# Modulation products in groups, and the expert sums gated and added by GpSimd

**Profile.** One profiled execution on the slowest core, in us unless ns is written; L12 is line 12 of the kernel. 1 busy time (PEld: TensorE's weight loads), 2 busy tenths in 40 slices (PEclk: granted clock), 3 DMA queues, 4 the chain that ended last, 5 costly groups with the idle time before them and its releaser, 6 DMA issues.

```text
span 1942.3 us, 26171 instructions
## 1 busy us (share of the span) xinstructions
PE 1847.8 (95%) x9334; PEld 1489.9 (77%) x9334; DVE 1241.2 (64%) x1459; ACT 1023.4 (53%) x1190; POOL 98.8 (5%) x149
## 2 busy tenths in 40 slices
PE   5999989899999999989989899999999999999996
PEld 3888855687888888887846778788878888888885
DVE  2654455544333332653565588888989898989897
ACT  3633345534222222552345377777777777777774
POOL 0254000000000000023100000000000000000000
PEclk9999999999999999998999789999999999999998
DMA  8321139323323223232237479999999999999996
GB/s 306 125 66 57 44 128 309 128 66 99 97 87 109 66 93 102 87 101 65 79 129 224 147 259 369 336 359 333 365 328 363 333 369 325 371 327 361 334 360 232
DMA packets 213132, 409.77 MB, mean 211 GB/s; under 512 B 13761, under 2 KB 62017, under 8 KB 213057
## 3 DMA queue, kind: packets, MB, share of 16 engines
q1 hardware_dynamic: 213056, 408.75, 60.2%
HBM read 407.65 MB, written 1.05 MB: 210 GB/s over the span
## 4 chain that ended last, share of the span: by engine, by line
PE 84%; DVE 5%; issue 5%; ACT 3%; DMA 2%; POOL 1%; SPq 0%; ACTq 0%; DVEq 0%; PEldq 0%
PE acc L760 34%; PE acc L836 18%; PE acc L1073 9%; PE acc L863 3%; PE acc L896 2%; PE tmp L885 2%; PE tmp L1021 2%; DMA raw<-w_mod 2%; PE acc L1190 2%; PE acc L951 1%; PE acc L973 1%; PE acc L885 1%; PE tmp L754 1%; ACT w_hi L412 1%; DVE w_lo L415 1%
## 5 line engine op out<-in xcount | busy, mean ns | idle before, releaser
L1885 DVE TENSOR_TENSOR w_lo<-e_raw,w_hi 128x2048 fp32r<-128x2048 f32 (+1 forms) x288 | 603.5, 2112 | 99.4 <-ACT w_hi L1415 97.5
L1415 ACT ACTIVATE w_hi<-e_raw 128x2048 fp32r<-128x2048 f32 (+1 forms) x288 | 507.6, 1773 | 155.3 <-PE acc L760 155.2
L760 PE MATMUL acc<-w_hi,hg_hi 128*128 128x512 f32 x704 | 280.6, 399 | 3.8 <-DVE w_lo L1885 2.9
L760 PE MATMUL acc<-w_hi,hg_lo 128*128 128x512 f32 x704 | 275.7, 392 | 0.0
L760 PE MATMUL acc<-w_lo,hg_hi 128*128 128x512 f32 x704 | 275.3, 391 | 0.0
L415 DVE TENSOR_TENSOR w_lo<-raw,w_hi 128x2048 fp32r<-128x2048 f32 (+2 forms) x68 | 152.8, 2263 | 133.9 <-ACT w_hi L412 133.8
L412 ACT ACTIVATE w_hi<-raw 128x2048 fp32r<-128x2048 f32 (+2 forms) x68 | 125.5, 1868 | 81.8 <-PE acc L836 62.5
L760 PEld LDWEIGHTS acc<-w_hi,hg_hi 128*128 128x128 f32 x704 | 132.8, 189 | 33.6 <-DVE w_lo L1885 6.5
L760 PEld LDWEIGHTS acc<-w_hi,hg_lo 128*128 128x128 f32 x704 | 132.7, 188 | 28.4
L760 PEld LDWEIGHTS acc<-w_lo,hg_hi 128*128 128x128 f32 x704 | 132.9, 189 | 26.0
L836 PE MATMUL acc<-w_hi,hT_hi 128*128 128x512 f32 x368 | 145.3, 395 | 5.2 <-DVE hT_lo L2338 5.2
(11 more groups left out here) (345 smaller groups left out, 3012.8 us busy)
## 6 DMA issues: line engine op xcount, KB each, us to landing
e_raw<-moe_w_gate SPq DMA_DIRECT2D x183, 512.0 KB, 5.4
e_raw<-moe_w_up SPq DMA_DIRECT2D x180, 512.0 KB, 5.1
e_raw<-moe_w_down SPq DMA_DIRECT2D x176, 512.0 KB, 6.1
raw<-w_mod SPq DMA_DIRECT2D x96, 512.0 KB, 5.0
raw<-w_in SPq DMA_DIRECT2D x44, 512.0 KB, 4.7
raw<-ffn_w_gate SPq DMA_DIRECT2D x22, 512.0 KB, 4.1
raw<-ffn_w_up SPq DMA_DIRECT2D x22, 512.0 KB, 5.1
raw<-ffn_w_down SPq DMA_DIRECT2D x20, 512.0 KB, 5.0
```

The lines of the kernel that those rows point to most:

```text
L760: mm = nc.tensor.matmul(bank[:, :], st[:, k0 + kk, :], e_moving(wt, q, kk, n0), start=(first and kk == 0 and wt is w_hi and st is st_hi), ...
L1415: ins = nc.scalar.activation(hi, src, ACT.Copy)
L1885: ins = tt(lo, src, hi.bitcast(F32), ALU.subtract)
```

**Old kernel.**

- time, median of 3 (lowest to highest): 1945.51 us (1944.47 to 1946.59)
- the profiled execution: time, span: 1944.4 us, 1942.3 us
- busy: TensorE, VectorE, ScalarE, GpSimd: 1847.8 (95%), 1241.2 (64%), 1023.4 (53%), 98.8 us (5%)
- mean granted TensorE clock: 0.977
- attention loops: about 269 to 362 us and 1000 to 1059 us
- expert loop: from about 1130 to 1922 us
- column step of 8 records, slab half of 8 records: 1.00 us, 1.06 us
- add of one scattered piece by VectorE in the expert loop: 740 ns, 4 per expert
- addition of gated `moe_sum` to x, behind the loop (L1932): 1.23 us, twice
- GpSimd's 128x256 subtraction in the recurrence (L1319): 702 ns

**Task.**

```python
# DEPTH = 2 layers, 256 context + 256 latent tokens, D_MODEL = 1024, all float32
cond, cond_ctx = jax.nn.silu(c), jax.nn.silu(c_ctx)
for l in range(DEPTH):
    mod = [m[:, None, :] for m in jnp.split(cond @ w_mod[l] + b_mod[l], 6, axis=-1)]
    mod_c = jnp.split(cond_ctx @ w_mod[l] + b_mod[l], 6, axis=-1)
    h = modulate(rmsnorm(x, norm_mix[l]), mod[0], mod[1])
    ...   # differential attention, latent attention, HGRN2, all from h @ w_in[l]
    x = x + mod[2] * (jnp.concatenate([oa, ob, og], axis=-1) @ w_out[l])
    h = modulate(rmsnorm(x, norm_ffn[l]), mod[3], mod[4])
    ...   # layer 0: y = swiglu(h, ...); layer 1: y = moe_swiglu(h, ...)
    x = x + mod[5] * y
return rmsnorm(x, norm_final)

def moe_swiglu(h, router, w_gate, w_up, w_down):
    ...   # top 2 of 8 experts, softmax weights -> gates (tokens x experts)
    for e in range(N_EXPERTS):
        out = out + gates[:, e:e + 1] * swiglu(t, w_gate[e], w_up[e], w_down[e])
```

**Patch.** Three things change. First, w_mod chunks of one layer are taken in groups of three to five: the conditioning columns of chunk c stand two columns further left in the 32 wide stationary operand, so that each chunk accumulates into its own two rows of one PSUM bank; ScalarE copies, TensorE turns and VectorE adds once per group. The first group (six slabs) of each layer is multiplied in the preparation ahead of the attention loop, the others are spread over the units. Second, in the expert loop the scatter is split: pieces 0 and 1 behind the fourth slab, 2 and 3 behind the sixth. ScalarE reads each piece with the token's gate as scale, GpSimd multiplies it by the layer's gate row and adds it to x; `moe_sum` is gone. Third, behind the loop the last expert's y is multiplied by the gate row before the scatter, and VectorE adds each of the four pieces to x in one operation. The layer's gate rows are also made earlier in the routing.

```diff
-MOD_BESIDE = [[(0, n, kh) for n in range(MOD_FIRST, MOD_CHUNKS) for kh in range(2)] + [(1, n, kh) for n in range(4) for kh in range(2)],
-              [(1, n, kh) for n in range(4, MOD_CHUNKS) for kh in range(2)]]
-MOD_ORDER = [(0, n) for n in MOD_HEAD] + [(0, n) for n in range(MOD_FIRST, MOD_CHUNKS)] + [(1, n) for n in range(MOD_CHUNKS)]
+MOD_GROUPS = [[[(0, n) for n in range(4, 7)], [(0, n) for n in range(7, 12)], [(1, n) for n in range(4)]],
+              [[(1, n) for n in range(4, 7)], [(1, n) for n in range(7, 12)]]]
+assert MOD_FIRST == 4 and MOD_CHUNKS == 12
+MOD_WIDE = 5
+MOD_ORDER = [(0, n) for n in MOD_HEAD] + [("group", l, g) for l in range(2) for g in range(len(MOD_GROUPS[l]))]
...
+    pick = np.zeros((P, 2 * MOD_WIDE))
+    for j in range(2 * MOD_WIDE):
...
-        scatter_banks = [tmp[2], tmp[3], tmp[1], tmp[0]]
+        scatter_banks = [tmp[2], tmp[3], tmp[2], tmp[3]]
+        last_banks = [tmp[2], tmp[3], tmp[1], tmp[0]]
...
+        def group_halves(l, g):
+
+            return [(ml, mn, c, kh) for c, (ml, mn) in enumerate(MOD_GROUPS[l][g]) for kh in range(2)]
+
+        def group_bank(g):
+            return (tmp[3], acc[3], acc[1])[g]
+
+        def columns_bank(g):
+            return (acc[1], acc[3], acc[1])[g]
+
+        def half_at(l, u):
+
+            return [(g, i) for g in range(1, len(MOD_GROUPS[l])) for i in range(len(group_halves(l, g))) if half_unit(l, g, i) == u]
+
+        def half_unit(l, g, i):
+
+            before = sum(len(group_halves(l, b)) for b in range(1, g))
+            every = sum(len(group_halves(l, b)) for b in range(1, len(MOD_GROUPS[l])))
+            return (before + i) * (len(units(l)) - 2) // every
+
+        def group_end(l, g):
+
+            return half_unit(l, g, len(group_halves(l, g)) - 1) + 1
...
-            def scatter(item, last):
-
-                pe.wait_ge(*(sig("y_last").at() if last else sig("e_y_lo").turn(1, item)))
+            def scatter(item, rs, last):
+
+                pe.wait_ge(*(sig("y_last").at(rs[0] // 2) if last else sig("e_y_lo").turn(1, item)))
                 pe.wait_ge(*sig("e_slot_pick").turn(0, item - 1))
-                pe.wait_ge(*sig("e_add").turn(3, item - 1))
-                pe.wait_ge(*sig("e_rest").turn(LAST, item - 1))
-                for r in range(4):
-                    t, n = divmod(r, 2)
-                    nc.tensor.matmul(scatter_banks[r][:, :], pick_slot[:, t, :], y_hi[:, n * 512:(n + 1) * 512], start=True, stop=False)
-                    nc.tensor.matmul(scatter_banks[r][:, :], pick_slot[:, t, :], y_lo[:, n * 512:(n + 1) * 512], start=False, stop=True)\
+                for r in rs:
+                    n, t = divmod(r, 2)
+                    if last:
+                        pe.wait_ge(*sig("e_share").turn(3, item - 1))
+                    else:
+                        pe.wait_ge(*(sig("e_share").turn(r - 2, item) if r >= 2 else sig("e_share").turn(r + 2, item - 1)))
+                    bank = (last_banks if last else scatter_banks)[r]
+                    nc.tensor.matmul(bank[:, :], pick_slot[:, t, :], y_hi[:, n * 512:(n + 1) * 512], start=True, stop=False)
+                    nc.tensor.matmul(bank[:, :], pick_slot[:, t, :], y_lo[:, n * 512:(n + 1) * 512], start=False, stop=True)\
...
-                    if q == 1:
-                        scatter(item, False)
-                    elif q == 3:
-                        pe.wait_ge(*sig("e_add").turn(3, item))
+                    if q == 3:
+                        scatter(item, (0, 1), False)
+                    elif q == 5:
+                        scatter(item, (2, 3), False)
+                    elif q == 7:
+                        pe.wait_ge(*sig("e_share").turn(2, item))
                         for t in range(2):
-                            mm = nc.tensor.transpose(tmp[0][:, t * P:(t + 1) * P], pick_tok[:, t, :].bitcast(F32), ident)
...
+                o = 2 * (MOD_WIDE - 1 - c)
                 for kk in range(4):
-                    mm = nc.tensor.matmul(bank[32 * kk:32 * kk + 32, :], cond_act[:, 4 * kh + kk, :], view(raw, i, 4, 512)[:, kk, :],
-                                          start=(kh == 0), stop=(kh == 1))
+                    mm = nc.tensor.matmul(bank[32 * kk:32 * kk + 32, :], cond_act[:, 4 * kh + kk, o:o + 32], view(raw, i, 4, 512)[:, kk, :],
+                                          start=(first and kh == 0), stop=(last and kh == 1))
...
+            def mod_columns(key, m, bank):
+
+                pe.wait_ge(*sig("mod_row").at(key))
+                if mod_before(key):
+
+                    pe.wait_ge(*sig("mod_cols").at(mod_before(key)))
                 for k in range(4):
-                    mm = nc.tensor.matmul(bank[:, 2 * k:2 * k + 2], mod_row[:, k * P:(k + 1) * P], c_("pick"), start=True, stop=True)
-                mm.then_inc(*sig("mod_cols_ps").did((l, n)))
+                    mm = nc.tensor.matmul(bank[:, 2 * m * k:2 * m * (k + 1)], mod_row[:, k * P:(k + 1) * P], c_("pick")[:, 0:2 * m], start=True, stop=True)
+                mm.then_inc(*sig("mod_cols_ps").did(key))
+
+            def group_product(l, g, i):
+
+                ml, mn, c, kh = group_halves(l, g)[i]
+                free = sig("mod_cols").at(("group", l, 0)) if g == 2 and i == 0 else None
+                mod_product(ml, mn, kh, group_bank(g), free, c, c == 0, i == len(group_halves(l, g)) - 1)
+
+            def group_columns(l, g):
+                mod_columns(("group", l, g), len(MOD_GROUPS[l][g]), columns_bank(g))
 
...
+                    if s < len(group_halves(l, 0)):
+                        group_product(l, 0, s)
...
-                    if mods_beside(l, u):
-                        ml, mn, kh = mods_beside(l, u)
-                        c = u // 2
-                        if kh and c:
-                            mod_columns(*mods_beside(l, u - 2)[0:2], beside_bank(c - 1))
-                        mod_product(ml, mn, kh, beside_bank(c), sig("mod_cols").at(mods_beside(l, u - 4)[0:2]) if c >= 2 else None)
-                c = len(MOD_BESIDE[l]) // 2 - 1
-                mod_columns(*MOD_BESIDE[l][-1][0:2], beside_bank(c))
+                    if u == 0:
+                        group_columns(l, 0)
+                    for g in range(1, len(MOD_GROUPS[l])):
+                        if u == group_end(l, g) + 1:
+                            group_columns(l, g)
+                    for g, i in half_at(l, u):
+                        group_product(l, g, i)
                 pe.wait_ge(*sig("attended").at((l, len(us) - 1)))
...
+            pool.wait_ge(*sig("gate_all").at((DEPTH - 1, 1, 1)))
             pool.wait_ge(*sig("h_rows").at(3))
-            nc.gpsimd.memset(moe_sum[:, :, :], 0.0).then_inc(*sig("moe_cleared").did())
+            pool.sem_inc(sig("e_shared").sem, sig("e_shared").each())
+
+            def body(item, e):
+                for r in range(4):
+                    n, t = divmod(r, 2)
+                    part = x[:, 2 + t, n * 512:(n + 1) * 512]
+                    pool.wait_ge(*sig("e_share").turn(r, item))
+                    nc.gpsimd.tensor_tensor(shares[:, r, :], shares[:, r, :], gate_row(DEPTH - 1, 1, 0)[:, n * 512:(n + 1) * 512], ALU.mult).then_inc(*sig("e_shared").did(("gated", r)))
+                    pool.wait_ge(*sig("e_shared").turn(("gated", r), item))
+                    nc.gpsimd.tensor_tensor(part, part, shares[:, r, :], ALU.add).then_inc(*sig("e_shared").did(("added", r)))
+
+            experts_loop(pool, body)
 
 
...
+                def share(rs):
+                    act.wait_ge(sig("e_cur").sem, 2 * item)
+                    for r in rs:
+                        act.wait_ge(*sig("e_scatter").turn(r, item))
+                        act.wait_ge(*sig("e_shared").turn(("added", r), item - 1))
+                        nc.scalar.activation(shares[:, r, :], scatter_banks[r][:, :], ACT.Copy, scale=cur[:, 2 + r % 2:3 + r % 2]).then_inc(*sig("e_share").did(r))
...
+                    if j == 1:
+                        share((2, 3))
                     high(4 * j + 6 if j < LAST else UP_SLABS + 3)
                     if j == 0:
+                        share((0, 1))
+                    if j == 1:
                         act.wait_ge(*sig("e_slot_ps").turn(0, item))
-                        nc.scalar.activation(pick_slot[:, :, :], tmp[0][:, 0:2 * P].rearrange("p (t n) -> p t n", t=2), ACT.Copy).then_inc(*sig("e_slot_pick").did(0))
+                        nc.scalar.activation(pick_slot[:, :, :], tmp[2][:, 0:2 * P].rearrange("p (t n) -> p t n", t=2), ACT.Copy).then_inc(*sig("e_slot_pick").did(0))
                 hidden_high(LAST)
...
-            act.wait_ge(*sig("e_used").turn(E_SLABS - 1, end - 1))
             act.wait_ge(*sig("e_scatter").turn(3, end - 1))
             for h in range(2):
-                nc.scalar.activation(y_hi[:, h * 512:(h + 1) * 512], acc[2 + h][:, :], ACT.Copy).then_inc(*sig("y_hi_last").did(h))
+                act.wait_ge(*sig("routed").at(("y_gated", h)))
```

(157 more changed lines are left out.)

22 lines of the change are left out of this document (3 added, 19 removed).

**Estimate beforehand.** Three places had three bounds: TensorE in attention, a nearly always busy TensorE in the experts, the chain behind the last expert. Gains of 10, 0 and 5 us made 15: 1945.5 becomes 1930.5 us, range 1921 to 1940.

**After the run.** Run time stayed within half a per cent, up by 0.33%.

The changed kernel takes 1951.21 us (median of 7 runs, 1949.29 to 1953.24), the kernel before 1944.47 us (median of 7, 1941.68 to 1946.64) beside it. The ratio is 1.0033, with a 95% interval of 1.0023 to 1.0044: slower, by about 6.7 us. The profiled execution has a span of 1947.5 us where that of before had 1942.3, at the same granted clock (0.978 against 0.977).

A forecast was written before the change was run, and what follows sets the result against it.

The forecast's parts named there:

- the one on the expert loop: Expert loop: VectorE loses four adds, ScalarE gains four copies, GpSimd eight operations, none the limit; no change expected.
- the strongest way to a slower kernel: Expert loop: GpSimd stretches w_lo splits, ScalarE's copies delay w_hi; 3 us per expert, 24 in all, 1954 us; slower 0.07.
- The step on attention: Attention in both layers: fewer column steps, six slab halves per layer moved into the preparation; 5 us from each, 10 gained.
- The step on the tail: Behind the last expert: scatter starts 3 us earlier, four pairs becoming single adds save 2.5 us; sum put at 5.

**Why the prediction was wrong.**

The kernel was forecast 15 us faster and became 6.7 us slower. The main cause is GpSimd beside VectorE in the expert loop. There VectorE splits every weight slab: it subtracts the rounded slab from the raw one, both in SBUF, and TensorE can't go on without the rest that this leaves. Such a split takes 2.29 us alone and about 3.04 beside GpSimd's multiplies and adds; over the loop the splits took 647.0 us and not 603.5, TensorE waited for them and for what follows them, and eight experts took 18.3 us more. With GpSimd's operations cut from 512 to 16 columns, and everything else as changed, the splits took 602.7 us, the loop 781.2 us (783.9 before) and the kernel 1929.73 us, 15 us below the kernel before. With the same number of GpSimd operations of 128x512 added to the kernel before, on tiles that nobody uses, the kernel took 1983.85 us, against 1944.70.

Point by point:

- The step that failed is the one on the expert loop. It said that VectorE loses four adds per expert, ScalarE gains four copies and GpSimd eight operations, that "engines that are not the limit get lighter or heavier", and put the loop's change at nothing. It added up each engine's work as if the engines did not touch. Moving four adds of 0.74 us took 3.0 us per expert from VectorE and brought 5.4 back as longer splits, and the loop took 2.3 us per expert more.
- The cost itself had been named, as the strongest way to a slower kernel: longer splits and late roundings by ScalarE, 3 us per expert, 24 in all, at 1954 us. It was 2.3 per expert, 18.3 in all, at 1951.21 us. Slower was given 0.07 because VectorE idled 11 us of 95. That was the wrong test: VectorE was busy 83.45 of 95 us afterwards too, and TensorE waited for it. By the kernel's code a split can start only when ScalarE has rounded the slab, and that only when TensorE has used the slab three before it; this is why idle time in one place need not help in another, an explanation that fits the waits and was not tried by itself. ScalarE's copies, which the same rival also blamed, cost nothing that was seen: with short GpSimd operations and all four copies the loop was 0.3 us per expert shorter than before.
- A hint lay in the trace before. VectorE's whole splits in the recurrence, where GpSimd subtracts, had a mean of 2483 ns, against 2290 in the expert loop (the row stands below this list). GpSimd's price was not worked out either: 702 ns for 128x256 was its time there. A 128x512 operation took 1.3 us alone and 3.2 to 3.4 beside splits, so that eight of them fill 24 us of each expert and meet eight splits.
- The step on attention expected 5 us from each of the two layers, for fewer column steps and for six slabs moved into the preparation. The w_mod groups alone made the kernel 7.2 us faster. The gain came from layer 0 only: its first output product starts at 378.1 to 381.6 us in four kernels with the groups, at 386.4 in two without, 5 to 8 us earlier. From there to layer 1's first output product it is 682.0 to 684.2 us with the groups, and 682.8 and 684.4 without. In layer 1 the changed kernel's score matmuls run from 991.8 to 1039.5 us, 7.7 us less than before (994.3 to 1049.7), but the stretch ahead of them, from layer 0's first output product, grew by 5.8 us and the one from the last score to the output product by 3.3. The six slabs in the preparation lie in the one. In the other the granted clock was 0.50 (1.2 GHz) for 13.6 us (1041.2 to 1054.8); it fell at the end of a wait of 1.3 us of TensorE for ScalarE. Before the change it was so for only 3.4 us (1061.0 to 1064.4), and w_mod slabs were multiplied up to 1053.5 us. Which part of the 9.1 us is due to what was not tried. So the mechanism held in layer 0, the 5 us of layer 1 were not gained, and the term was too large by 3 us.
- The step on the tail expected 3 us up to the first scatter, as the gating of `moe_sum` goes, and 2.5 behind it, as four pairs of operations become four single adds; it put their sum of 5.5 at 5. It was 6.1 us: 3.2 up to the scatter (5.7 to 2.5 us from the last product) and 2.9 behind it. This step held.

The splits in the recurrence of the kernel before, 60 to 215 us:

```profile
L415 DVE TENSOR_TENSOR w_lo<-raw,w_hi 128x2048 fp32r<-128x2048 f32 x8 | 19.9, 2483 | 29.0 <-ACT w_hi L412 29.0
```

The sum by what was measured: 7.0 ahead of the loop and 6.1 behind it are gained, 18.3 in it are lost, which makes the 5.2 us between the two profiled spans. The kernel with GpSimd's operations cut short measured 1929.73 us, next to the forecast of 1930.5, but that is luck in part: attention gave 3 us less than its term, the tail 1 us more and the loop 2.7 us that had been put at nothing, four runs lay between 1925 and 1932 us, and that kernel leaves most of the gating and adding out.

The Trainium skill bears on this in "SBUF — State Buffer", section "Who interferes with whom": "A DVE instruction with two SBUF inputs contends with a GpSimd instruction that reads SBUF". By that rule the splits and GpSimd's two-input operations contend, and VectorE's product `e_tok` and its subtraction `eT_lo`, with one input in PSUM, do not. The traces agree: 2.29 to 3.04 us for the splits, 0.68 us for the other two with and without GpSimd. The same section also says that PE and ACT never wait on anyone; ScalarE's rounding of a slab took 1917 ns in both kernels.

**What to carry to other kernels.**

Work handed from VectorE to GpSimd is not free for VectorE: set what it gives up (here 3.0 us per expert) against what its two-input SBUF operations lose beside GpSimd (here 5.4 us), and look for operations beside it that read from PSUM instead. Idle time of an engine inside a ring of a few buffers is no slack to be spent anywhere; ask which wait ends it (here 11 us of idle time in 95 did not take up 2.4 us more per expert). And when two kernels differ by several parts, marks that both have (here the gathers) split a small net difference into the large ones it is made of.

**What the runs showed of the hardware.**

- GpSimd and VectorE lengthened each other, and not by the same amount: GpSimd's 128x512 operation went from 1.3 to between 3.2 and 3.4 us, VectorE's 128x2048 subtraction of two SBUF tensors (the split) from 2.29 to 3.04. Eight GpSimd operations, 10.7 us of work alone (8 x 1.34), cost the splits 5.4 us, half of it.
- GpSimd's operation was not lengthened beside VectorE's operations that have one input in PSUM: 1.29 and 1.30 us beside the four adds of 0.74 us, in the kernel before with GpSimd's load added.
- The cost was nearly proportional to the number of operations: four operations cost the splits 2.5 us per expert, eight cost 5.4, and eight of 16 columns nothing that can be seen (602.7 against 603.5 us).
- Where GpSimd was beside splits of half slabs as well, in the kernel before with GpSimd's load added, their mean went from 1222 to 1584 ns.
